# Order of the last norm: sums inside the gate and down products, all adds ahead of the last multiplications, tiles 0 and 1 on GpSimd

### What does this kernel compute?

```python
def rmsnorm(x, g):
    xf = x.astype(jnp.float32)
    y = xf * lax.rsqrt(jnp.mean(xf * xf, axis=-1, keepdims=True) + EPS)
    return (y * g.astype(jnp.float32)).astype(x.dtype)
...
        hf = rmsnorm(x, norm_ffn_g[i])
        x = x + (jax.nn.silu(hf @ w_gate[i]) * (hf @ w_up[i])) @ w_down[i]
    return rmsnorm(x, norm_final_g)
```

### What was edited?

TensorE sums the squares of tiles 0 and 1 between the gate and the up product of block 1 of the last group's tiles 2 and 3, those of tile 2 inside the last down product (after chunk 3), and those of tile 3 behind chunks 4 to 7 and after it. ScalarE makes the norms of tiles 0 and 1 ahead of the third SiLU of these tiles, and the norm of tile 2 after three squares of tile 3. GpSimd multiplies tiles 0 and 1 and two chunks of tile 2, in two operations a chunk (by the reciprocal root, then by the gain); VectorE does all adds first and then the rest of tile 2 and tile 3. The norm of tile 3 has another PSUM bank. The store of tile 3 is by single chunks. A norm that takes over a buffer RX waits for the last chunk of the tile that had it, on either engine.

```diff
--- before.py
+++ after.py
@@ -473,6 +473,8 @@
     s_osq = sig("out_squares")
     t_out = sig("out_stored")
 
+    s_fin = s_xw
+
     banks = Banks()
     dr = Ring(6, 2)
     gl = Ring(0, 4)
@@ -489,7 +491,11 @@
 
     def norm_bank(key):
 
-        return 6 if key[0] == "xa" else 0
+        return 6 if key[0] == "xa" else 1 if key == ("out", 3) else 0
+
+    def final_by_pool(m, c):
+
+        return m < 2 or (m == 2 and c >= 6)
 
 
 
@@ -916,6 +922,9 @@
                 for kc in range(8):
                     ins = pe.matmul(pb(bg), wg[gi % 2][:, kc, ci * 128:(ci + 1) * 128], hx[m][:, kc, :], kc == 0, kc == 7)
                 ins.then_inc(*s_gmm.inc(gi, m, ci))
+                if gi == 5 and m >= 2 and ci == 1:
+                    for c in range(8):
+                        out_sum(m - 2, c)
                 pe.wait_ge(*banks.take(bu, s_aT, gi, m, ci))
                 for kc in range(8):
                     ins = pe.matmul(pb(bu), wu[gi % 2][:, kc, ci * 128:(ci + 1) * 128], hx[m][:, kc, :], kc == 0, kc == 7)
@@ -931,8 +940,12 @@
                     pe.wait_ge(*s_aT.at(gi, m, ci))
                     ins = pe.matmul(pb(b), wd[gi % 2][:, ci, oc * 128:(oc + 1) * 128], aT[(gi * 4 + m) % 2][:, ci, :], ci == 0, ci == n - 1)
                 ins.then_inc(*s_dmm.inc(gi, m, oc))
-                if gi == 5 and m == 3 and oc >= 2:
-                    out_sum(3, oc - 2)
+                if gi == 5 and m == 3:
+                    if oc == 3:
+                        for c in range(8):
+                            out_sum(2, c)
+                    if oc >= 4:
+                        out_sum(3, oc - 4)
 
         def out_sum(m, c):
             pe_norm_sum(pe, ("out", m), c, hx[m][:, c, :], s_osq, MT)
@@ -944,16 +957,11 @@
                 if gi == 0 and m == 0:
                     for c in (6, 7):
                         pe_ff_sum(pe, 3, c)
-                if gi == 5 and m >= 2:
-                    for c in range(8):
-                        out_sum(m - 2, c)
                 if before:
                     down(*before)
                 before = (gi, m)
-        for c in range(8):
-            out_sum(2, c)
         down(*before)
-        for c in (6, 7):
+        for c in range(4, 8):
             out_sum(3, c)
 
 
@@ -1185,7 +1193,7 @@
 
         r = rst_of[key]
         if key in rst_before:
-            act.wait_ge(*s_mul.at(*rst_before[key], 7))
+            act.wait_ge(*(s_fin if rst_before[key][0] == "out" else s_mul).at(*rst_before[key], 7))
         act.wait_ge(*s_nsum.at(*key, 7))
         act.activation(out=r[:, 0:n], in_=pb(norm_bank(key))[:, 0:n], func=AF.Ln, scale=1.0 / D, bias=epsT[:]).then_inc(*s_nln.inc(*key))
         act.wait_ge(*s_nln.at(*key))
@@ -1233,15 +1241,17 @@
     def act_ff(act):
         def silus(gi, m):
             for ci in range(groups[gi][1]):
+                if gi == 5 and m >= 2 and ci == 2:
+                    act_norm(act, ("out", m - 2), MT)
                 act.wait_ge(*s_gmm.at(gi, m, ci))
                 k = s_seq[gi, m, ci]
                 if k >= 2:
                     act.wait_ge(*s_aT.at(*s_list[k - 2]))
                 act.activation(out=sg[k % 2][:], in_=pb(1 + ci % 2), func=AF.Silu).then_inc(*s_sg.inc(gi, m, ci))
 
-        def squares(m):
+        def squares(m, chunks=range(8)):
             act.wait_ge(*s_umm.at(5, m, groups[5][1] - 1))
-            for oc in range(8):
+            for oc in chunks:
                 act.wait_ge(*s_xr3.at(5, m, oc))
                 act.activation(out=hx[m][:, oc, :], in_=x_res[m][:, oc, :], func=AF.Square).then_inc(*s_osq.inc(m, oc))
 
@@ -1250,12 +1260,11 @@
                 silus(gi, m)
                 if gi == 0 and m == 0:
                     act_norm(act, ("ff", 3), MT)
-                if gi == 5 and m >= 2:
-                    act_norm(act, ("out", m - 2), MT)
                 if gi == 5 and m:
                     squares(m - 1)
+        squares(3, range(3))
         act_norm(act, ("out", 2), MT)
-        squares(3)
+        squares(3, range(3, 8))
         act_norm(act, ("out", 3), MT)
 
 
@@ -1582,6 +1591,8 @@
 
         def final(m):
             for c in range(8):
+                if final_by_pool(m, c):
+                    continue
                 dve.wait_ge(*s_osq.at(m, c))
                 dve_mul(dve, ("out", m), c, x_res[m][:, c, :], x_res[m][:, c, :], 3, MT)
 
@@ -1592,13 +1603,11 @@
                 if gi == 0 and m == 0:
                     for c in range(8):
                         dve_mul(dve, ("ff", 3), c, hx[3][:, c, :], x_res[3][:, c, :], 2, MT)
-                if gi == 5 and m >= 2:
-                    final(m - 2)
                 if before:
                     adds(*before)
                 before = (gi, m)
+        adds(*before)
         final(2)
-        adds(*before)
         final(3)
 
 
@@ -1699,6 +1708,19 @@
     def pool_ff(pool):
         for gi in range(2, 6):
             ffn_weights(pool, gi)
+
+        def gain(m, c):
+            pool.wait_ge(*s_fin.at("rms", m, c))
+            pool.tensor_scalar(out=x_res[m][:, c, :], in0=x_res[m][:, c, :], scalar1=gcol[:, 3, c:c + 1], scalar2=None, op0=ALU.mult).then_inc(*s_fin.inc("out", m, c))
+
+        mine = [(m, c) for m in range(4) for c in range(8) if final_by_pool(m, c)]
+        for i, (m, c) in enumerate(mine):
+            pool.wait_ge(*s_nrs.at("out", m))
+            pool.wait_ge(*s_osq.at(m, c))
+            pool.tensor_tensor(out=x_res[m][:, c, :], in0=x_res[m][:, c, :], in1=rst_of["out", m], op=ALU.mult).then_inc(*s_fin.inc("rms", m, c))
+            if i:
+                gain(*mine[i - 1])
+        gain(*mine[-1])
 
 
     def sp_ssd(sp):
@@ -1833,9 +1855,11 @@
 
     def sp_ff(sp):
         for m in range(4):
-            for c in range(1, 8, 2):
-                sp.wait_ge(*s_mul.at("out", m, c))
-                sp.dma_start(out=outT_v[:, c - 1:c + 1, TILE[m] * MT:(TILE[m] + 1) * MT], in_=x_res[m][:, c - 1:c + 1, :]).then_inc(*t_out.dma(m, c))
+            for c in range(8):
+                if c % 2 or m == 3:
+                    sp.wait_ge(*(s_fin if final_by_pool(m, c) else s_mul).at("out", m, c))
+                    lo = c if m == 3 else c - 1
+                    sp.dma_start(out=outT_v[:, lo:c + 1, TILE[m] * MT:(TILE[m] + 1) * MT], in_=x_res[m][:, lo:c + 1, :]).then_inc(*t_out.dma(m, c))
         sp.wait_ge(*t_out.at(3, 7))
 
     s_list = [(gi, m, ci) for gi in range(6) for m in range(4) for ci in range(groups[gi][1])]
```

### Where does the old version spend its time?

One profiled execution on the slowest core, in us unless ns is written; L12 is line 12 of the kernel. 1 busy time (PEld: TensorE's weight loads), 2 busy tenths in 40 slices (PEclk: granted clock), 3 DMA queues, 4 the chain that ended last, 5 costly groups with the idle time before them and its releaser, 6 DMA issues.

```text
span 1631.8 us, 23913 instructions; the slowest of 8 cores (1611.4 to 1631.8 us)
## 1 busy us (share of the span) xinstructions
PE 1431.5 (88%) x8390; PEld 668.0 (41%) x8390; DVE 861.4 (53%) x1216; ACT 596.8 (37%) x951; POOL 245.6 (15%) x169
## 2 busy tenths in 40 slices
PE   1888999888884779999996889998999999999974
PEld 0344444444543433434342434443444444444431
DVE  5145436888878735739481433534533333344536
ACT  1555545666665523132322334453211111111233
POOL 1244436363335210000000010000000000000000
PEclk9999999999997888889998999999999999999997
DMA  9611212120105968221266547002231312121014
GB/s 169 164 42 49 78 52 78 33 66 14 40 14 104 174 158 129 85 72 46 85 119 153 103 78 154 1 0 40 39 52 26 53 27 39 20 39 20 1 52 155
DMA packets 84643, 115.27 MB, mean 71 GB/s; under 512 B 7728, under 2 KB 54832, under 8 KB 82736
## 3 DMA queue, kind: packets, MB, share of 16 engines
q0 software_dynamic: 46816, 41.45, 18.1%
q1 hardware_dynamic: 37712, 72.29, 14.2%
HBM read 129.49 MB, written 25.69 MB: 95 GB/s over the span
## 4 chain that ended last, share of the span: by engine, by line
PE 67%; DVE 11%; ACT 8%; issue 8%; DMA 4%; SPq 1%; DVEq 0%; POOL 0%; ACTq 0%; POOLq 0%
PE PS L71 66%; ACT L77 2%; DVE sb_R L86 2%; DVE sb_RA L89 2%; DMA xr_s<-sb_xp 2%; DVE sb_RX L80 2%; DMA sb_RA<-xT_prev 1%; ACT sb_RK L77 1%; DVE sb_Sst L80 1%; DVE sb_RA L86 1%; ACT sb_R L77 1%; DVE sb_t L80 1%; DMA sb_flag<-flag 1%; ACT sb_RB L77 1%; SPq L95 1%
## 5 line engine op out<-in xcount | busy, mean ns | idle before, releaser
L71 PE MATMUL PS<-sb_R 128*128 128x512 bf16 (+2 forms) x2096 | 445.0, 366 | 33.2 <-DVE sb_R L86 17.6
L71 PEld LDWEIGHTS PS<-sb_R 128*128 128x128 bf16 x2096 | 187.7, 101 | 262.1 <-issue 102.4
L77 ACT ACTIVATE sb_sg<-PS 128x512 bf16<-128x512 f32 x88 | 52.5, 597 | 367.5 <-PE PS L71 364.4
L80 DVE TENSOR_TENSOR sb_aT<-PS,sb_sg 128x512 bf16<-128x512 f32 x88 | 60.8, 691 | 237.4 <-PE PS L71 231.2
L71 PE MATMUL PS<-sb_aT,sb_R 128*128 128x512 bf16 x704 | 163.0, 389 | 14.2 <-DVE sb_R L80 7.1
L71 PE MATMUL PS<-sb_RA 128*128 128x512 bf16 x592 | 146.5, 384 | 21.5 <-ACT sb_xbcT L77 8.3
L71 PE MATMUL PS<-sb_R,sb_Wob 128*128 128x512 bf16 x512 | 126.0, 403 | 7.0 <-ACT sb_R L77 5.8
L71 PEld LDWEIGHTS PS<-sb_aT,sb_R 128*128 128x128 bf16 x704 | 69.9, 100 | 102.2 <-issue 27.8
L71 PE MATMUL PS<-sb_R,sb_RA 128*128 128x512 bf16 x480 | 106.5, 379 | 1.0 <-DVE sb_R L86 0.9
L77 ACT ACT_TABLE_LOAD x69 | 88.5, 1283 | 41.1 <-DMA sb_flag<-flag 23.3
L80 POOL TENSOR_TENSOR sb_xw<-sb_xdt,sb_ex 128x1024 bf16<-128x1024 bf16 x31 | 68.2, 2201 | 193.0 <-DVE sb_xdt L80 193.0
(11 more groups left out here) (155 smaller groups left out, 1802.7 us busy)
## 6 DMA issues: line engine op xcount, KB each, us to landing
sb_RA<-xT_own SPq DMA_DIRECT2D x10, 1024.0 KB, 7.3
sb_RA<-xT_prev SPq DMA_DIRECT2D x8, 1024.0 KB, 7.3
sb_xp<-xT_own SPq DMA_DIRECT2D x24, 256.0 KB, 3.2
xr_s<-sb_xp SPq DMA_DIRECT2D x24, 256.0 KB, 3.3
hT_s<-sb_R SPq DMA_DIRECT2D x5, 1024.0 KB, 11.0
yT_s<-sb_ynT SPq DMA_DIRECT2D x16, 256.0 KB, 2.4
sb_R<-hT_s SPq DMA_DIRECT2D x4, 1024.0 KB, 9.0
sb_R<-w_in POOLq DMA_DIRECT2D x8, 512.0 KB, 25.9
```

The costliest lines, as they stand in the source:

```text
L71: return Quiet() if self.e is None else self.e.matmul(out=out, lhsT=lhsT, rhs=rhs, start=start, stop=stop)
L77: return Quiet() if self.e is None else self.e.activation(**kw)
L80: return Quiet() if self.e is None else self.e.tensor_tensor(**kw)
```

### How long did it take before?

| | |
|---|---|
| time, median of 3 runs | 1636.24 us (1630.16 to 1793.31) |
| the profiled execution | 1633.56 us |
| its span on the slowest core | 1631.8 us (cores: 1611.4 to 1631.8) |
| PE busy | 1431.5 us (88%) |
| DVE busy | 861.4 us (53%) |
| ACT busy | 596.8 us (37%) |
| POOL busy | 245.6 us (15%) |

### What happened to the run time?

Change in run time: -0.6%.

The changed kernel took 1623.32 us (median of 20 runs, 1611.29 to 1802.95) against 1635.95 us for the kernel before in the same comparison (median of 20, 1621.3 to 1814.26). The ratio is 0.994, with a 95% interval of 0.9922 to 0.9958: about 10 us less, a small gain, and within 2%. The forecast was 1610 us and 24 to 25 us less. (Medians and extremes hold all runs; the ratio leaves out runs in which one die showed a lower clock.)

The account below looks back on a forecast made before the run. The prediction had TensorE's pauses removed and tile 3 held by its buffer until GpSimd finished tile 1, starting 24.4 us earlier; with 5.39 us of multiplications and the last store kept, 24 to 25 us less than 1634: 1610 us, range 1602 to 1623.

Parts of the forecast that it names:

- What acts before the change, and its removal: End of the path: VectorE's whole-tile multiplication ahead of the adds makes TensorE stand 20.7 us; the change removes all three pauses.
- Its last sum: TensorE, running on from 1560.7 us through its matmuls and sums without pauses, was to end at 1592.1 us.
- the norm of tile 3 ready, but for the buffer: After TensorE's last sum: norm of tile 3 possible near 1594.9 instead of 1622.85, if its buffer were free.
- a chunk on GpSimd at 2.45 us: GpSimd's multiplications: two operations a chunk, estimated from 1.23 us on average for one f32 tensor operation.
- 16 chunks of GpSimd: GpSimd's multiplication of tiles 0 and 1: from 1558, ends at 1597, which frees the buffer for tile 3's norm.
- tile 3 starts 50 us into it: VectorE's multiplications of tile 3 were to start at about 1598.4, 24.4 us earlier, once GpSimd finished tile 1.
- its slower row: GpSimd's f32 tensor operation took 1.55 us in one run of eight, against 1.23 us on average.
- the last store stays: End of the span: the 3.6 us from the last multiplication to the end stay, the store a little shorter.

### Why was the prediction wrong?

**The main cause.** The gain was 10 us and not 24 because the end is bound by GpSimd's pace. It needs a pair of operations for each of its chunks, 2.78 us a pair and 3.43 us while VectorE multiplies, and two things wait for its last chunk of tile 1: the norm of tile 3 (ScalarE waited 12.78 us to overwrite the reciprocal root) and, through the order of the store queue, all stores of tiles 2 and 3, 4.2 MB, of which 1.6 MB had been ready for 7 us. With GpSimd's second operation, the multiplication by the gain, left out and all else as changed, the kernel took 1599.97 us, 0.9855 of the kernel before on the same chip: about 24 us less where the change itself brings about 10. (Below, the end stretch is the time on one core from the start of the gate products of tile 2 in the last group to the end: 83.35 us before and 74.22 us after on the slowest cores.)

**What acts before the change, and its removal: right.** The prediction said that VectorE's multiplication of whole tiles ahead of the adds stops TensorE for 7.08, 7.08 and 6.52 us and costs it clock. After, there is no such pause, and TensorE is busy 24.98 of 25.30 us at a granted clock of 1.00 (2.4 GHz), where it had 0.79 over the last 32 us before tile 3's multiplications. Its last sum ends 45.0 us into the end stretch, 1.4 us behind the forecast. VectorE's second block of adds keeps up (12 adds in 7.68 us). The prediction had the norm of tile 3 ready, but for the buffer, at 1594.9, which is 46.5 us into the stretch: with a buffer of its own it was ready then, 46.5 us in.

**The term mis-sized: a chunk on GpSimd at 2.45 us.** The prediction said that 16 chunks of GpSimd end 48.5 us into the stretch and tile 3 starts 50 us into it, 24.4 us earlier. GpSimd began 0.5 us later than forecast and took 47.1 us for the 16 chunks instead of 39.2. The trace gives the parts: the multiplication by the gain column took 1.55 us against 1.26 us of the two-tensor one, so a pair is 2.78 us on its own and 16 pairs are 5.3 us more; two of the pairs ran beside VectorE's multiplications at 3.43 us, 1.3 us more, a slowing that the prediction put at nothing; and the first operation of the next chunk stands ahead of each chunk's second, 1.26 us more at the end. That sums to 7.9 us. Tile 3 so started 58.8 us into the stretch where 50 was forecast, which cost 8.8 us of the forecast gain. The prediction had said that the multiplication by a column was in no row of the kernel before; its slower row (1.55 us an operation) taken for both would have given 3.1 us a chunk and a start some 10 us later.

**The step that was missing: "the last store stays".** The prediction carried the 3.6 us from the last multiplication to the end over from the kernel before. It held only there, where tile 2 had been stored long before. After, the end came 9.6 us behind the last multiplication, and the multiplications of tile 3 took 5.85 us instead of 5.39. The slower GpSimd explains only when the stores were released; that six chunks of tile 2, ready at 1597.5, went out together with tile 3 comes from Sync's order, tile after tile, which puts them behind GpSimd's last chunk of tile 1 at 1604.5. With only the order of the stores changed, the time from tile 3's first multiplication to the end fell from 15.4 to 11.0 us and the kernel to 0.9918 of the one before. Even at the forecast pace this step would have been off: with GpSimd at one operation a chunk, faster than any forecast, the end still came 7.4 us behind the last multiplication. An estimate from the runs: from the first store of tile 2 to the end it was 16.6 us in the changed kernel, and 16.2 us where tile 3, with a buffer of its own, was all multiplied by then. With GpSimd through tile 1 at the forecast 48.5 us, the end stretch would so be about 65 us, some 18 us less than before. Of the 15 us that the forecast had too many, about 9 belong to GpSimd's pace and 6 to the stores.

**The sum.** 24.4 us forecast, less 8.8 us for the start of tile 3 and less 6.5 us for the tail, is 9.1 us: the difference of the end stretches of the two slowest cores (83.35 and 74.22). The kernel moved the way that was forecast, by about 40% of what was forecast, and its 1623.32 us lie just above the range, which ended at 1623.

**The two costs don't add.** Taking away only the buffer wait started tile 3 8.7 us earlier and gained nothing (end stretch 75.15 against 74.18 us), since the stores still waited for GpSimd. What both together would bring, a buffer of its own and the new order of stores, was not tried. Whoever reads only the longest wait, 12.78 us on ScalarE, expects the gain there.

**What GpSimd's share is worth.** With VectorE doing all multiplications behind the adds, the kernel took 0.9941 of the one before, the same as with GpSimd. So the gain of the change comes from the order of adds and sums, which takes TensorE's pauses away. The 12 us of VectorE time that GpSimd takes over (18 chunks of 0.67 us) save nothing: without GpSimd, 8 MB of stores at about 306 GB/s ((8 x 290 + 10 x 315 + 9 x 310) / 27) set the end, 9.4 us after the last multiplication.

**GpSimd beside VectorE.** VectorE's adds, with one input in PSUM, stayed at 0.69 us beside GpSimd at 1.26 and 1.55 us. Its multiplications, with two tensors in SBUF, went from 0.67 to 1.17 us, and GpSimd's pair from 2.78 to 3.43 us. The SBUF page of the Trainium skill (SBUF — State Buffer, "SBUF: two separate sides") says that a VectorE operation with two SBUF inputs and a GpSimd operation that reads SBUF share an exclusive lock: the one that starts first holds it for the whole instruction, and the other blocks. This case's rows agree on which operations meet. They don't agree that one fully blocks the other: VectorE did about three multiplications in each GpSimd pair of 3.43 us, and 3 x 0.67 + 2.78 = 4.8 us would be needed one after the other. The measurement decides.

### What carries over to other kernels?

Before work is moved to a slower engine, list everything that waits for its last piece, the reuse of small buffers and in-order queues above all, and multiply the pace by the number of pieces: 0.33 us a chunk was 5.3 us here. Where several tiles finish near the end, ask how many bytes are still to be stored when the last one is computed: with full queues, the time from the last operation to the end is that divided by the store rate, not the time of one store. And order a store queue by when the data are ready.

### What did the runs show of the hardware?

- On GpSimd the multiplication of a 128x512 f32 tile by one column took 1.55 us, longer than the multiplication of two such tiles (1.26 us). VectorE does both in one operation of 0.67 us.
- VectorE's multiplications with two SBUF tensors and GpSimd's operations slow each other: 0.67 to 1.17 us on VectorE (1.09 us in the run with the buffer of its own), 1.26 to 1.48 us and 1.55 to 2.00 us on GpSimd. Adds that read PSUM neither slow nor are slowed (0.69 us beside GpSimd's 1.26 and 1.55 us).
- At the end of the program, where each of the eight cores has its stores (how far they fall together is not shown), a core's queues at a DMA share of about 1 moved 290 to 366 GB/s in stretches of 3 us, and about 306 GB/s over 27 us, while VectorE brings out 262 KB every 0.67 us (391 GB/s by 262 KB / 0.67 us). A run of such multiplications is so bound by its stores.
- The Trainium skill's page on DMA (DMA: Bandwidth & Descriptors, "Where 436 GB/s comes from") puts a core's share of the memory's bandwidth at about 358 GB/s; the sustained figure here lay below that, at 306 GB/s over 27 us; one stretch of 3 us had 366.
